# Layout of the 16 tokens handled apart in a mixture-of-experts layer: by head and token over the partitions

## The edit

Before, an apart token was one step: its 128 rows (one for each head and choice) lay over the partitions, and a copy of that token's x was spread to all partitions by a 512 KB load. Now a step k is one choice k of all 8 heads and 16 tokens: partition h*16+t holds the row that head h of token t chose as its k-th. One buffer with x of the 16 tokens, repeated for each head, serves all 16 steps. Expert numbers are computed on the side that has tokens on the partitions, and moved by eight small loads; so are the gates. After gelu, the products with the gates are spread over 8 columns of heads and turned to (head, choice) x token by one matmul (`apart`), and split into three bf16 parts as before.

The places change too: the gather steps stand at tiles 42, 44, ..., 72 in place of 52, 55, ..., 97; the decode steps at 22, 24, 32, 34, ..., 42 in place of 22, 24, ..., 36, with the second token half first. The test for `apply` is rewritten without moving it.

```diff
@@ -247,10 +247,12 @@
 APART = 16
 SD = S - APART
 APART_GROUP = SD // TOK
-APART_AT = [52 + 3 * k for k in range(APART)]
-APART_END = 100
-ROWS, X_ALL = 4, 3
-ROWS_AT = E_TILES - 4 * (ROWS + X_ALL)
+APART_AT = [42 + 2 * k for k in range(APART)]
+APART_END = APART_AT[-1] + 3
+ROWS = 4
+ROWS_AT, X_AT = E_TILES - 4 * ROWS, 80
+DECODE_AT = [22, 24] + [32 + 2 * k for k in range(DECODE - 2)]
+DECODED = [(1, 0), (1, 1), (0, 0), (0, 1)]
 
 
 def slot(n):
@@ -307,7 +309,7 @@
 def table_order():
 
     out = []
-    g = 0
+    g, turn = 0, None
     for j in range(E_TILES):
         out.append(("down", j))
         if j == 0:
@@ -316,15 +318,23 @@
             out += [("route", 2 * j + 2), ("route", 2 * j + 3)]
         if j == 30:
             out.append(("softmax", 0))
-        if j >= 22 and j % 2 == 0 and (j - 22) // 2 < DECODE:
-            out.append(("decode", (j - 22) // 2))
+        if j in DECODE_AT:
+            out.append(("decode", DECODE_AT.index(j)))
+        if j in APART_AT:
+            out.append(("product", APART_AT.index(j)))
+        if j - 1 in APART_AT:
+            out.append(("dot", APART_AT.index(j - 1)))
+        if j == APART_END:
+            out.append(("spread", 0))
+        if j == APART_END + 3:
+            out.append(("apart", 0))
         if j == 44:
             out.append(("index", 0))
-        if 0 < g <= GROUPS and out[-2] == ("gates", g - 1):
+        if 0 < g <= GROUPS and turn == j - 1:
             out.append(("apply", g - 1))
         if g < GROUPS and j >= HALF + g * 15 // 8:
             out.append(("gates", g))
-            g += 1
+            g, turn = g + 1, j
         if j == E_TILES - 3:
             out += [("act", 0), ("act", 1)]
     out += [("act", 2), ("act", 3)]
@@ -442,12 +452,17 @@
         act_at = place["at"]
         place["at"] += 1024
         one1_end = sb("one1_end", [P, TOK // 2, HALF, 2], BF16)
-        expert = sb("expert", [P, APART], U32)
-        dots = sb("dots", [P, APART])
+        expert = sb("expert", [P, TOPK], U32)
+        dots = sb("dots", [P, TOPK])
         rest_g = sb("rest_g", [P, APART])
         apart_g = [sb(f"apart_g{i}", [P, APART], BF16) for i in range(3)]
+        expert_tok = sb("expert_tok", [P, PH, TOPK], U32)
+        apart_w = sb("apart_w", [P, TOPK])
+        of_head = sb("of_head", [P, PH])
+        of_token = sb("of_token", [P, APART])
         rows = [sb(f"rows{i}", [P, D], at=R_at + (ROWS_AT + 4 * i) * S * 4) for i in range(ROWS)]
-        x_all = [sb(f"x_all{i}", [P, D], at=R_at + (ROWS_AT + 4 * (ROWS + i)) * S * 4) for i in range(X_ALL)]
+        x_apart = sb("x_apart", [P, D], at=R_at + X_AT * S * 4)
+        spread = sb("spread", [P, PH, TOPK], at=R_at + ROWS_AT * S * 4)
         assert place["at"] <= nc.sbuf_usable_end, place["at"] - nc.sbuf_usable_end
 
         ln_last = sb("ln_last", [P, 2, D], at=B_at)
@@ -594,10 +609,11 @@
         one_ready, gates_done, gated = (
             sem("one_ready"), sem("gates_done"), sem("gated"))
         act_hi, act_lo = sem("act_hi"), sem("act_lo")
-        apart_x, expert_ready, products, dots_done, apart_gelu = (
-            sem("apart_x"), sem("expert_ready"), sem("products"), sem("dots_done"), sem("apart_gelu"))
+        expert_ready, products, dots_done, apart_gelu, spread_ready, apart_done = (
+            sem("expert_ready"), sem("products"), sem("dots_done"), sem("apart_gelu"), sem("spread_ready"),
+            sem("apart_done"))
+        expert_in, apart_x_in, apart_w_in = sem("expert_in"), sem("apart_x_in"), sem("apart_w_in")
         rows_in = [sem(f"rows_in{i}") for i in range(ROWS)]
-        x_all_in = [sem(f"x_all_in{i}") for i in range(X_ALL)]
         dve_step, silu_ready = sem("dve_step"), sem("silu_ready")
         first_half, third_quarter = sem("first_half"), sem("third_quarter")
         block = ctx.enter_context(nc.Block())
@@ -696,22 +712,24 @@
                 pool.tensor_tensor(lo[slot(n)][:], raw[slot(n)][:], hi[hi_slot(n)][:].bitcast(FP32), ALU.subtract)\
                     .then_inc(lo_pool, 1)
 
-            pool.wait_ge(norm_ready, 2 * NT)
-            pool.dma_start(a["apart"], x2[P - APART:P, NT - 1, :]).then_inc(apart_x, 16)
+            own = slice(P - APART, P)
+            pool.wait_ge(shifted, 1)
+            for h in range(PH):
+                pool.dma_start(x_apart[h * APART:(h + 1) * APART, :], x2[own, NT - 1, :]).then_inc(apart_x_in, 16)
             pool.wait_ge(expert_ready, 1)
-            pool.wait_ge(apart_x, 16)
-            for k in range(APART):
-                pool.wait_ge(tile_used, DOWN + APART_AT[k] - 6)
+            for h in range(PH):
+                pool.dma_start(expert[h * APART:(h + 1) * APART, :], expert_tok[own, h, :]).then_inc(expert_in, 16)
+            pool.wait_ge(expert_in, 16 * PH)
+            for k in range(TOPK):
+                pool.wait_ge(tile_used, DOWN + APART_AT[k] - 5)
                 if k >= ROWS:
                     pool.wait_ge(dots_done, k - ROWS + 1)
                 pool.indirect_dma_start(rows[k % ROWS][:], None, a["down_rows"],
                                         bass.IndirectOffsetOnAxis(expert[:, k:k + 1], 0))\
                     .then_inc(rows_in[k % ROWS], 16)
-                pool.wait_ge(tile_used, DOWN + APART_AT[k] - 5)
-                if k >= X_ALL:
-                    pool.wait_ge(products, k - X_ALL + 1)
-                pool.dma_start(x_all[k % X_ALL][:], a["apart"][k:k + 1, :].broadcast_to([P, D]))\
-                    .then_inc(x_all_in[k % X_ALL], 16)
+            pool.wait_ge(gate_ready, 1)
+            for h in range(PH):
+                pool.dma_start(apart_w[h * APART:(h + 1) * APART, :], chosen_s[own, PH + h, :]).then_inc(apart_w_in, 16)
 
             pool.wait_ge(h_out, E_TILES)
             for i, name in enumerate(("ln_g", "ln_b")):
@@ -922,14 +940,13 @@
                     if j not in WIDE:
                         act.activation(H[:, j, 0:SD], psG[j % 2][:, 0:SD], ACT.Gelu).then_inc(h_out, 1)
                     split(DOWN + j + DEPTH)
-                    if j - 1 in APART_AT:
-                        k = APART_AT.index(j - 1)
-                        act.wait_ge(products, k + 1)
-                        act.activation(rows[k % ROWS][:], rows[k % ROWS][:], ACT.Copy, accum_out=dots[:, k:k + 1])\
-                            .then_inc(dots_done, 1)
-                    if j == APART_END:
-                        act.wait_ge(dots_done, APART)
-                        act.activation(dots[:], dots[:], ACT.Gelu).then_inc(apart_gelu, 1)
+                elif what == "dot":
+                    act.wait_ge(products, j + 1)
+                    act.activation(rows[j % ROWS][:], rows[j % ROWS][:], ACT.Copy, accum_out=dots[:, j:j + 1])\
+                        .then_inc(dots_done, 1)
+                elif what == "spread":
+                    act.wait_ge(dots_done, TOPK)
+                    act.activation(dots[:], dots[:], ACT.Gelu).then_inc(apart_gelu, 1)
                 elif what == "turn_query":
                     take_query(j)
                 elif what == "route":
@@ -1340,7 +1357,8 @@
             step.wait()
 
             def decode(i):
-                c, first = i // 4, i // 2 % 2 * PH
+                t, c = DECODED[i // 2]
+                first = t * PH
                 units = slice(first, first + PH)
                 rows = PH * TOPK // 2
                 e = picked_e[:, c, units].rearrange("p u k a -> p (u k) a")
@@ -1424,12 +1442,25 @@
 
             def product(k):
                 dve.wait_ge(rows_in[k % ROWS], 16 * (k // ROWS + 1))
-                dve.wait_ge(x_all_in[k % X_ALL], 16 * (k // X_ALL + 1))
-                dve.tensor_tensor(rows[k % ROWS][:], rows[k % ROWS][:], x_all[k % X_ALL][:], ALU.mult).then_inc(products, 1)
+                if k == 0:
+                    dve.wait_ge(apart_x_in, 16 * PH)
+                dve.tensor_tensor(rows[k % ROWS][:], rows[k % ROWS][:], x_apart[:], ALU.mult).then_inc(products, 1)
+
+            def spread_heads():
+                by_head = ident[:].rearrange("p (h t) -> p h t", t=APART)
+                step(dve.tensor_reduce(of_head[:], by_head, AX.X, ALU.add))
+                step(dve.tensor_reduce(of_token[:], by_head.rearrange("p h t -> p t h"), AX.X, ALU.add))
+                dve.wait_ge(apart_gelu, 1)
+                dve.wait_ge(apart_w_in, 16 * PH)
+                step(dve.scalar_tensor_tensor(out=dots[:], in0=dots[:], scalar=GATE_SCALE, in1=apart_w[:],
+                                              op0=ALU.mult, op1=ALU.mult))
+                step.wait()
+                dve.tensor_tensor(spread[:], dots[:].unsqueeze(1).broadcast_to([P, PH, TOPK]),
+                                  of_head[:].unsqueeze(2).broadcast_to([P, PH, TOPK]), ALU.mult).then_inc(spread_ready, 1)
 
             def apart_gates():
-                dve.wait_ge(apart_gelu, 1)
-                step(dve.tensor_tensor(rest_g[:], dots[:], gT[:, SD:S], ALU.mult))
+                dve.wait_ge(apart_done, 1)
```

(23 more changed lines are left out.)

## The program it belongs to

```python
s = jnp.einsum('thcd,hcnd->thcn', qry, sub_keys)
s1, i1 = lax.top_k(s[:, :, 0], 16)
s2, i2 = lax.top_k(s[:, :, 1], 16)
cand_s = s1[..., :, None] + s2[..., None, :]      # 256 candidates
cand_i = i1[..., :, None] * 128 + i2[..., None, :]
top_s, top_pos = lax.top_k(cand_s, 16)
expert = jnp.take_along_axis(cand_i, top_pos, axis=-1)
gate = jax.nn.softmax(top_s, axis=-1)
# 128 experts for a token, E = 8 heads * 16
a = gelu(jnp.einsum('ted,td->te', down[expert], t))
out = jnp.einsum('te,ted->td', a * gate, up[expert])
```

## Baseline

| | us |
|---|---|
| time before, median of 3 runs | 1059.81 |
| lowest to highest | 1058.21 to 1060.43 |
| the profiled execution | 1060.5 span |
| TensorE matmul busy | 1034.0 (97%) |
| VectorE busy | 786.4 (74%) |
| ScalarE busy | 526.2 (50%) |
| GpSimd busy | 125.7 (12%) |
| DMA moved | 203.47 MB, mean 192 GB/s |

### One profiled run, no edit

How to read it: one execution, slowest core, us unless ns; L and a number is a source line. 1 busy time by engine, 2 the same in 40 slices (tenths; PEclk the granted TensorE clock), 3 DMA queues, 4 the chain that set the end, 5 groups by cost and what they waited for, 6 DMA issues and landing times.

```text
span 1060.5 us, 18902 instructions
## 1 busy us (share of the span) xinstructions
PE 1034.0 (97%) x7628; PEld 925.0 (87%) x7628; DVE 786.4 (74%) x1396; ACT 526.2 (50%) x842; POOL 125.7 (12%) x96
## 2 busy tenths in 40 slices
PE   9999999999999989999999999999999999999997
PEld 8987888898799979999999999988888888888885
DVE  5667767857499996457988887698888885555565
ACT  5564544554465554455555544544444444454561
POOL 3000000000079960121111000000000000000000
PEclk9999999999999999999999999999999999999999
DMA  9943334733246655797878555655555556665671
GB/s 324 376 144 102 102 117 159 257 123 106 95 159 199 198 183 157 262 316 277 292 244 282 160 180 179 195 197 168 177 178 167 172 176 186 195 197 190 190 255 42
DMA packets 56662, 203.47 MB, mean 192 GB/s; under 512 B 6512, under 2 KB 7072, under 8 KB 56192
## 3 DMA queue, kind: packets, MB, share of 16 engines
q1 hardware_dynamic: 49536, 178.28, 51.5%
q0 software_dynamic: 6464, 23.46, 6.4%
q10 hardware_dynamic: 576, 0.52, 0.2%
HBM read 200.60 MB, written 1.11 MB: 190 GB/s over the span
## 4 chain that ended last, share of the span: by engine, by line
PE 80%; DVE 12%; DMA 5%; ACT 2%; issue 1%; SPq 0%; DVEq 0%
PE psS L1890 16%; PE psT L1890 15%; PE psG L1500 12%; PE psG L1502 11%; PE psG L1501 11%; DMA raw<-in_down 4%; PE psO L1858 1%; DVE unit_c L1148 1%; PE psO L1859 1%; PE psT L1876 1%; PE psO L1782 1%; PE psS L1500 1%; PE psS L1502 1%; PE psS L1501 1%; DVE ranked_i L1147 1%
## 5 line engine op out<-in xcount | busy, mean ns | idle before, releaser
L729 ACT ACTIVATE hi<-raw 128x1024 fp32r<-128x1024 f32 x325 | 343.4, 1059 | 302.0 <-DMA raw<-in_up 181.2
L974 DVE TENSOR_TENSOR lo<-raw,hi 128x1024 fp32r<-128x1024 f32 x291 | 354.4, 1221 | 104.4 <-ACT hi L729 101.9
L1500 PE MATMUL psG<-b_two,hi 128*128 128x240 f32 (+1 forms) x1088 | 305.5, 281 | 8.0 <-DVE lo L974 4.8
L1501 PE MATMUL psG<-b_two,hi 128*128 128x240 f32 (+1 forms) x1088 | 300.6, 276 | 0.0
L1502 PE MATMUL psG<-b_two,lo 128*128 128x240 f32 (+1 forms) x1088 | 300.6, 276 | 0.0
L1500 PEld LDWEIGHTS psG<-b_two,hi 128*128 128x128 f32 x1088 | 207.0, 190 | 10.8 <-DVE lo L974 8.0
L1501 PEld LDWEIGHTS psG<-b_two,hi 128*128 128x128 f32 x1088 | 207.2, 190 | 0.1
L1502 PEld LDWEIGHTS psG<-b_two,lo 128*128 128x128 f32 x1088 | 206.9, 190 | 0.0
L1478 DVE TENSOR_TENSOR act_lo<-H,act_hi 128x256 fp32r<-128x256 f32 x128 | 53.6, 422 | 90.2 <-ACT act_hi L953 90.0
L696 POOL TENSOR_TENSOR lo<-raw,hi 128x1024 fp32r<-128x1024 f32 x34 | 84.3, 2492 | 102.2 <-ACT hi L729 101.9
L923 ACT ACTIVATE H<-psG 128x240 f32<-128x240 f32 x128 | 47.0, 367 | 96.6 <-PE psG L1502 96.1
(11 more groups left out here) (363 smaller groups left out, 1619.9 us busy)
## 6 DMA issues: line engine op xcount, KB each, us to landing
raw<-in_down SPq DMA_DIRECT2D x128, 512.0 KB, 3.8
raw<-in_up SPq DMA_DIRECT2D x128, 512.0 KB, 3.7
raw<-in_w_stream SPq DMA_DIRECT2D x73, 512.0 KB, 3.7
x_all<-apart_x POOLq DMA_DIRECT2D x16, 512.0 KB, 6.2
w<-in_w SPq DMA_DIRECT2D x4, 512.0 KB, 11.7
xT<-in_xT SPq DMA_DIRECT2D x4, 256.0 KB, 5.7
memT<-in_memT SPq DMA_DIRECT2D x1, 1024.0 KB, 6.5
x_tok<-in_x_tok POOLq DMA_DIRECT2D x1, 1024.0 KB, 7.9
```

The source lines that it names most:

```text
L729: act.activation(hi[hi_slot(n)][:], raw[slot(n)][:], ACT.Copy).then_inc(hi_done, 1)
L974: dve.tensor_tensor(lo[slot(n)][:], raw[slot(n)][:], hi[hi_slot(n)][:].bitcast(FP32), ALU.subtract)\
L1500: pe.matmul(out, hi_l, hi_r, start=start, stop=False)
L1501: pe.matmul(out, hi_l, lo_r, start=False, stop=False)
```

## Forecast, written ahead of the run

TensorE was taken to set the pace, its matmuls back to back but for a few stalls. Minus 7.4 us (tile 34) and minus 3.5 us (small stalls) made minus 10.9 us: 1049.0 us, range 1045.5 to 1055 us.

## Timing with the edit

Run time went down by 1.2%.

The kernel after takes 1045.88 us (median of 4 runs, 1044.37 to 1049.74) beside 1059.01 us (1056.66 to 1060.43) for the kernel before: 13.1 us less, ratio 0.9879, 95% interval 0.9856 to 0.9901. The profiled execution has a span of 1042.5 us, beside 1060.5 us before. Of these 18 us, 1.8 us were there ahead of the change: the first `down` load was issued at 281.0 us, before at 282.8 us. All the rest lies between tile 34 and the end of the `down` tiles; from the first `up` load (654.4 us, before 672.4) to the last (1012.8 us, before 1030.9) both kernels take the same time.

What follows compares the result with a forecast made beforehand.

Steps and rivals of the forecast that it cites:

- The stall before tile 34: TensorE's wait of 4.8 us for VectorE's first low part, plus slow clock, in 390:410; all goes: minus 7.4 us.
- the small stalls during the gathers: TensorE stalls from 450 to 590 us, put at 6 to 7 us in all; the change takes minus 3.5 us.
- the 3 us that were to stay: Stalls expected to remain: a product every two tiles, not three, and VectorE saturated for tiles 64 to 72; about 3 us.
- The way to a slower kernel: Tighter products hold up ScalarE and VectorE, each costing TensorE 1.25 us, 20 us in all; about 1065 us; slower 0.04.

## Afterwards

### Why the prediction came out as it did

The time fell by 13.1 us (1059.01 to 1045.88 us; ratio 0.9879, 0.9856 to 0.9901), of a forecast 10.9 us. It has two causes of about equal weight, both shown by runs: two decode steps in place of five stand ahead of the first low part that VectorE owes TensorE (5.8 to 7.7 us), and 8.4 MB of loads no longer cross the DMA engines while the tiles stream (5.9 us together with the rest of the new layout; 8.5 us for the loads alone when put back at the new tiles).

**The stall before tile 34 was read rightly.** The forecast took 7.4 us from it: 67 matmuls missing in 20 us, at 0.11 us each, with the wait of 4.8 us and the lower clock behind it in one number. With the decode steps moved alone, the kernel before took 5.8 us less (ratio 0.9945, 0.9923 to 0.9967); with them moved back alone, the kernel after took 7.7 us more. The forecast size lies between. In the kernel after, the stretch from 390 to 410 us looks like this:

```profile
390.00:410.00 20.00, 20.00 (x181) 20.00 (x180) 17.50 (x21) 10.66 (x16) 5.78 (x10) 1.00 0.72 225
```

181 matmuls at clock 1.00, where the kernel before passes 114 at 0.83. The rest, beside the wait of 4.8 us, is the clock. Right behind the wait, at 397.8 us, the kernel before runs like this:

```profile
397.80:402.00 4.20, 4.15 (x19) 4.15 (x20) 4.10 (x7) 0.00 (x0) 0.00 (x0) 0.50 0.00 0
402.00:410.00 8.00, 8.00 (x73) 8.00 (x72) 6.86 (x8) 3.66 (x6) 0.00 (x0) 1.00 0.47 153
```

19 matmuls pass in 4.2 us at clock 0.50, the lower of the two levels (1.2 in place of 2.4 GHz); at 0.11 us each, as behind 402 us, they would have taken 2.1 us. Wait and clock together make 6.9 us, and the gelu results agree: from tile 33's to tile 34's it took 9.75 us in the kernel before and 2.90 us in the kernel after, 6.85 us less. So counting matmuls (7.4 us) came close, and the wait alone would have been too small; the time with the decode steps moved alone (3.5 to 8.2 us less) could not by itself have told 4.8 from 7.4 us. The Trainium skill, page "TensorE: Matmul & The Clock Gate", section "What's actually happening", says that the default state is throttled and activity releases the throttle; the trace agrees, as clock 0.50 follows the wait, and the kernel that does not wait has clock 1.00 there. The low part itself started 7.9 us earlier, where the forecast had 6.6 us; the last section tells why.

**The step that was mis-sized is the small stalls during the gathers.** The forecast valued them at 6 to 7 us and let 3 us of them stay, because a product came every two tiles and VectorE would be saturated for tiles 64 to 72: minus 3.5 us. What the runs showed in its place is 5.9 us for the new layout without the loads (ratio 0.9889 with the gathers and products at their old tiles and no loads, 0.9945 with the old layout and the loads, both with the decode moved), and 1.1 us, which can't be told from nothing, for moving the gathers and products. So the whole 6 to 7 us went, and the 3 us that were to stay did not. VectorE did fill up as forecast, but TensorE did not wait for it:

```profile
490.00:510.00 20.00, 20.00 (x225) 19.87 (x223) 19.45 (x26) 12.90 (x20) 0.00 (x0) 1.00 0.58 186
```

VectorE is busy 19.45 of 20 us there, TensorE passes 225 matmuls, and its waits for one-hots in the whole kernel add up to 0.2 us. The step from a full VectorE to a stalled TensorE is what failed.

**Which part of the change ended these stalls was left open in the forecast, and the runs settle it.** It named two things, fewer bytes and products moved ahead of the gates. With 16 loads of 512 KB put back into the kernel after, its products left in place, 8.5 us came back. They came back as well when each load read 128 different rows in place of one row 128 times (ratio 0.9953 beside 0.9959), and did not when each moved an eighth of the bytes (0.9888, beside 0.9879 for the kernel after). So it is neither the issuing on GpSimd, nor the waits of the products, nor the reading of one row, but the volume: the bytes or, as no run separates them, the packets that carry them. With the loads put back at the new tiles, the DMA share rises to 0.95 and the `down` tiles land after 5.7 us at the median in place of 4.3 us. ScalarE makes their high part late, and gelu, which stands behind it in ScalarE's order, comes late to TensorE. At the old tiles the same is smaller: from 430 to 590 us a `down` tile landed after 4.7 us at the median and 7.4 us at most with the loads, 4.5 and 5.7 us without, and TensorE waited 7.3 and 4.2 us. The gathers alone lengthen a landing too (up to 7.2 us in the kernel after). The chain of the kernel before has the path in one piece after another (start, us, what):

```profile
506.38 6.82 DMA raw<-in_down
513.26 0.94 issue
514.20 0.86 ACT rows L928
...
515.33 0.27 ACT H L923
...
515.73 0.35 PE psG L1500
```

The piece called issue is ScalarE's high part of that tile (1.06 us from 513.23 us); a row sum of the gathered tokens (`rows`) stands between it and gelu (`H`).

The Trainium skill, page "DMA: Bandwidth & Descriptors", section "Issuing engines are not separate DMA queues", says that transfers started by the scalar, sync or gpsimd engine run on the same 16 DMA engines and interleave. The runs agree: 16 loads of 512 KB issued by GpSimd lengthened those issued by SyncE from 4.3 to 5.7 us at the median.

**The way to a slower kernel did not come.** It had each of the tighter products cost TensorE 1.25 us, 20 us in all. That price was read from a stretch whose chain holds both a late tile (5.88 us to land) and a product (1.22 us) ahead of the one-hots. With the loads gone, the stretches from 410 to 470 us, with a product every two tiles and no one-hots, pass 174 to 181 matmuls where 181 is the most. Beside one-hots the products at their old tiles still go with 3.4 us of waits in three places, so part of the price was theirs; at the new tiles it is 0.2 us.

**What stays open.** Whether the moved products are worth anything: 1.1 us lies inside the intervals, while a profile with them at the old tiles has 3.4 us of waits for one-hots where the kernel after has 0.2 us. In these two profiles the last gelu of the `down` tiles, counted from the first, came 3.2 us later with the products at the old tiles. Also, the loads cost more at the new tiles (8.5 us) than at the old (5.9 us), but with the intervals of the four ratios that difference is not shown. One tile that took 10.6 us to land right after the first gathers is not the reason: with another source no tile did, and the kernel took as long.

### What to carry to other kernels

Where one engine streams without a pause, size a stall by the matmuls missing from a stretch and not by its wait, as the clock behind the wait costs too, and find the first item that an in-order engine owes after a long stage: what stands ahead of it can perhaps be put off to where that engine is half idle. A load that nobody is seen to wait for still has a price if a stream beside it has little slack: count its bytes against the stream, 8.4 MB in 85 to 130 us here made 6 to 8.5 us. An engine that is full for a stretch need not stall the one behind it. Before crediting a move in the schedule, run the move and the removed traffic apart.

### What the runs showed of the hardware

One VectorE instruction took 2.7 times as long while GpSimd computed beside it. In the kernel before, GpSimd worked on its last low parts up to 387.1 us; the timelines of GpSimd and VectorE show, before and then after:

```profile
375.83 11.27 POOL L696 TENSOR_TENSOR lo<-raw,hi 128x1024 fp32r<-128x1024 f32 x4
...
384.88 3.31 DVE L1354 TENSOR_TENSOR picked_e<-picked_e,ranked_f 128x2048 f16<-128x2048 f16 x1
...
391.20 1.23 DVE L1354 TENSOR_TENSOR picked_e<-picked_e,ranked_f 128x2048 f16<-128x2048 f16 x1
...
379.22 5.39 POOL L712 TENSOR_TENSOR lo<-raw,hi 128x1024 fp32r<-128x1024 f32 x2 [0.30 <-ACT hi L747]
```

3.31 us beside GpSimd, 1.23 us alone. The slow one ended at 388.19 us, 1.1 us after GpSimd's last subtraction, as if it had begun only then. In the kernel after GpSimd was done with its subtractions by 384.6 us; the instruction ahead of this one, begun at 382.38 us, took 3.31 us and also ended 1.1 us after that (385.69 us), and this one, at 385.73 us, took 1.23 us. Of the 7.9 us by which tile 34's low part started earlier, 2.1 us are this and 6.6 us the three decode steps; VectorE left the top-k 0.8 us later. The Trainium skill, page "SBUF — State Buffer", section "SBUF: two separate sides", describes a port pair that VectorE and GpSimd share under an exclusive lock; durations and ends fit it, though no run here took GpSimd's work away.

Sixteen loads that put one 4 KB row on 128 partitions cost as much as sixteen that read 128 rows each (1056.62 and 1056.72 us).
